# Convolution taps of keys and values that read PSUM, with overlapping halves and ScalarE's copy as the first tap

### What does this kernel compute?

```python
h = rmsnorm(h_res, norm1_g[l])
proj = h @ w_in[l]
(fq, fk, fv, f_logit, gq, gk, gv, b_logit, a_logit, gz, gate_logit) = jnp.split(proj, IN_SPLIT, axis=-1)
...
qkv = jax.nn.silu(causal_dwconv(jnp.concatenate([gq, gk, gv], axis=-1), gdn_conv_w[l]))   # 4 taps, per channel
gq, gk, gv = jnp.split(qkv.astype(f32), 3, axis=-1)
```

### Which lines change?

The taps of VectorE read the two PSUM banks instead of a copy in SBUF. For that each half of a k or v unit is computed with the four tokens ahead of it (`HALO`), so its matmuls have 268 columns instead of 264, and `h_hi` and `h_lo` have four zero columns in front. ScalarE's instruction out of PSUM now multiplies by the tap of the current token and writes `conv_out`; VectorE adds the other three. The pair of banks is free when VectorE's last tap is done.

```diff
-                h_hi = sb(window, "h_hi", [P, KD, L], F32R)
-                h_lo = sb(window, "h_lo", [P, KD, L], F32R)
+                h_hi = sb(window, "h_hi", [P, KD, HALO + L], F32R)
+                h_lo = sb(window, "h_lo", [P, KD, HALO + L], F32R)
...
+        def wide_pair(a):
+            return ps[:, 2 * a:2 * a + 2, 0:HALO + HL]
...
+        def wait_taken(engine, u):
+            if u in GDN_OF:
+                engine.wait_ge(sem("conv"), (GDN_OF[u] + 1) * (GDN_TAPS - 1))
+            else:
+                engine.wait_ge(sem("taken"), sum(n not in GDN_OF for n in range(u + 1)))
...
-                        mm = nc.tensor.matmul(out[:, half, :], a(s, k), x[:, k, half * HL:(half + 1) * HL],
+                        mm = nc.tensor.matmul(out[:, half, :], a(s, k),
+                                              x[:, k, HALO - halo + half * HL:HALO + (half + 1) * HL],
                                               start=start and n == 0, stop=stop and n == 2)
...
             def kv(u, part):
                 if part == 0:
                     pe.wait_ge(sem("w_lo"), u + 1)
                     if u >= 2:
-                        pe.wait_ge(TAKEN[u % 2], u // 2)
+                        wait_taken(pe, u - 2)
                 for k in range(part * KD // 4, (part + 1) * KD // 4):
-                    mm = split_products(pair(u % 2), UNIT_PARTS, u % 2, k, k == 0, k == KD - 1)
+                    out, halo = (wide_pair(u % 2), HALO) if u in GDN_OF else (pair(u % 2), 0)
+                    mm = split_products(out, UNIT_PARTS, u % 2, k, k == 0, k == KD - 1, halo)
...
             def take(u):                                        (ScalarE)
                 what, j = KV[u]
                 act.wait_ge(sem("kv_done"), u + 1)
+                if u in GDN_OF:
+                    b = GDN_OF[u]
+                    if b == 0:
+                        act.wait_ge(sem("taps_halved"), 1)
+                    if b >= 2:
+                        act.wait_ge(sem("woven"), b - 1)
+                    nc.scalar.activation(halves(conv_out[:, b % 2, :]), wide_pair(u % 2)[:, :, HALO:], ACT.Copy,
+                                         scale=param("gdn_taps", b * GDN_TAPS + GDN_TAPS - 1)).then_inc(sem("first_tap"), 1)
+                    return
...
-                    elif b >= 2:
-                        act.wait_ge(sem("conv"), (b - 1) * GDN_TAPS)
-                nc.scalar.copy(halves(dst), pair(u % 2)).then_inc(TAKEN[u % 2], 1)
+                nc.scalar.copy(halves(dst), pair(u % 2)).then_inc(sem("taken"), 1)
...
             def take(u):                                        (VectorE)
-                dve.wait_ge(TAKEN[u % 2], u // 2 + 1)
-                taps(b, range(0, GDN_TAPS // 2))
+                dve.wait_ge(sem("first_tap"), b + 1)
+                taps(b, range(1, GDN_TAPS - 1))
             def take_rest(u):
                 if u in GDN_OF:
-                    taps(GDN_OF[u], range(GDN_TAPS // 2, GDN_TAPS))
+                    taps(GDN_OF[u], range(GDN_TAPS - 1, GDN_TAPS))
             def taps(b, some):
+                u = b if b < HEADS else b - HEADS + FIRST_V
                 for i in some:
                     at = GDN_TAPS - 1 - i
                     tap = param("gdn_taps", b * GDN_TAPS + at)
-                    src = conv_in[:, b % 2, at:at + L]
-                    if i == 0:
-                        nc.vector.tensor_scalar(conv_out[:, b % 2, :], src, tap, None, ALU.mult
-                                                ).then_inc(sem("conv"), 1)
-                    else:
-                        dve.wait_ge(sem("conv"), b * GDN_TAPS + i)
-                        nc.vector.scalar_tensor_tensor(conv_out[:, b % 2, :], src, tap, conv_out[:, b % 2, :],
-                                                       ALU.mult, ALU.add).then_inc(sem("conv"), 1)
+                    src = wide_pair(u % 2)[:, :, HALO - i:HALO - i + HL]
+                    if i > 1:
+                        dve.wait_ge(sem("conv"), b * (GDN_TAPS - 1) + i - 1)
+                    nc.vector.scalar_tensor_tensor(halves(conv_out[:, b % 2, :]), src, tap,
+                                                   halves(conv_out[:, b % 2, :]), ALU.mult, ALU.add
+                                                   ).then_inc(sem("conv"), 1)
```

More of the change, by code:

```diff
@@ L72 @@
 FIRST_FK, FIRST_FV = HEADS, 2 * HEADS + FOX_BLOCKS
+FIRST_V = HEADS + FOX_BLOCKS
 OWN_UNITS = ([("fq", b) for b in range(FOX_BLOCKS)] + [("gq", j) for j in range(HEADS)]
@@ L80 @@
         + [("up", n) for n in range(2 * FF_BLOCKS)] + [("down", n) for n in range(FF_BLOCKS)])
+HALO = 4
 RING = 6
@@ L286, in build_trunk @@
             with ExitStack() as window:
-                h_hi = sb(window, "h_hi", [P, KD, L], F32R)
-                h_lo = sb(window, "h_lo", [P, KD, L], F32R)
+                h_hi = sb(window, "h_hi", [P, KD, HALO + L], F32R)
+                h_lo = sb(window, "h_lo", [P, KD, HALO + L], F32R)
                 w_hi = sb(window, "w_hi", [P, 2, UNIT], F32R)
                 w_lo = sb(window, "w_lo", [P, 2, UNIT], F32R)
-                conv_in = sb(window, "conv_in", [P, 2, GDN_TAPS - 1 + L])
+                fv_in = sb(window, "fv_in", [P, 2, L])
                 work = sb(window, "work", [P, 2, L])
@@ L396, in build_trunk @@
         SIDE_READY, SIDE_FREE = sem("side_ready"), sem("side_free")
-        TAKEN = [sem("taken0"), sem("taken1")]
+        def wait_taken(engine, u):
[3 more added lines that the diff above has]
+                engine.wait_ge(sem("taken"), sum(n not in GDN_OF for n in range(u + 1)))
         UNIT_USED = sem("unit_used")
@@ L412, in input_low @@
             engine.wait_ge(sem("n1_hi"), k + 1)
-            ops.tensor_tensor(h_lo[:, k, :], h32[:, k % 2, :], h_hi[:, k, :].bitcast(F32), ALU.subtract
+            ops.tensor_tensor(h_lo[:, k, HALO:], h32[:, k % 2, :], h_hi[:, k, HALO:].bitcast(F32), ALU.subtract
                               ).then_inc(sem(f"n1_lo{k % 2}"), 1)
@@ L591, in _, with split_products @@
         def _(pe):
-            def split_products(out, w, s, k, start, stop):
+            def split_products(out, w, s, k, start, stop, halo=0):
                 hi, lo = w
@@ L624, in first @@
                 pe.wait_ge(sem("small_lo"), 1)
+                pe.wait_ge(sem("pads"), 1)
                 pe.wait_ge(sem("w_lo"), 1)
@@ L630, in first @@
                         logits.then_inc(SIDE_READY, 1)
-                    mm = split_products(pair(0), UNIT_PARTS, 0, k, k == 0, k == KD - 1)
+                    mm = split_products(wide_pair(0), UNIT_PARTS, 0, k, k == 0, k == KD - 1, HALO)
                 mm.then_inc(sem("kv_done"), 1)
@@ L740, in turn_v @@
                 u = FIRST_FV + b
-                pe.wait_ge(TAKEN[u % 2], u // 2 + 1)
+                wait_taken(pe, u)
                 for t in range(NT):
                     mm = nc.tensor.transpose(ps[0:T, 6 + t // 3, (t % 3) * P:(t % 3 + 1) * P],
-                                             conv_in[:, b % 2, GDN_TAPS - 1 + t * T:GDN_TAPS - 1 + (t + 1) * T],
+                                             fv_in[:, b % 2, t * T:(t + 1) * T],
                                              const("ident"))
@@ L794, in _ @@
             pe.wait_ge(SIDE_FREE, SIDE_NO[("fk_norm", FOX_BLOCKS - 1)] + 1)
-            for s in range(2):
-                pe.wait_ge(TAKEN[s], len(KV) // 2)
+            for u in range(len(KV) - 2, len(KV)):
+                wait_taken(pe, u)
             pe.wait_ge(sem("nf_split"), 2)
@@ L1059, in first @@
                     nc.scalar.copy(h_own[:, k, :], h32[:, k % 2, QI0:])
-                    nc.scalar.copy(h_hi[:, k, :], h32[:, k % 2, :]).then_inc(sem("n1_hi"), 1)
+                    nc.scalar.copy(h_hi[:, k, HALO:], h32[:, k % 2, :]).then_inc(sem("n1_hi"), 1)
                 act.wait_ge(sem("selects_loaded"), 16)
@@ L1094, in take @@
                 else:
-                    b = GDN_OF.get(u, 2 * HEADS + j)
-                    dst = conv_in[:, b % 2, GDN_TAPS - 1:]
-                    if what == "fv" and j >= 2:
+                    dst = fv_in[:, j % 2, :]
+                    if j >= 2:
                         act.wait_ge(SIDE_READY, SIDE_NO[("turn_v", j - 2)] + 1)
-                    elif b >= 2:
-                        act.wait_ge(sem("conv"), (b - 1) * GDN_TAPS)
-                nc.scalar.copy(halves(dst), pair(u % 2)).then_inc(TAKEN[u % 2], 1)
+                nc.scalar.copy(halves(dst), pair(u % 2)).then_inc(sem("taken"), 1)
             def silu(b):
-                act.wait_ge(sem("conv"), (b + 1) * GDN_TAPS)
+                act.wait_ge(sem("conv"), (b + 1) * (GDN_TAPS - 1))
                 if b:
@@ L1117, in fk_sq @@
                     u = FIRST_FK + b
-                    act.wait_ge(TAKEN[u % 2], u // 2 + 1)
+                    wait_taken(act, u)
                     if b < 2:
@@ L1347, in first @@
             def first(_):
+                nc.vector.memset(h_hi[:, :, 0:HALO].bitcast(F32), 0.0)
```

(12 more changed lines are left out.)

### What did one profiled run look like?

The page is one execution under the profiler, slowest core; times in us unless marked ns, Lnnn a source line. Parts: engine busy times, 40 slices in busy tenths (PEclk is TensorE's granted clock), DMA queues, the critical chain, the costliest instruction groups (busy, mean ns, idle before and its releaser), DMA issues.

```text
span 581.0 us, 9630 instructions; the slowest of 8 cores (571.8 to 581.0 us)
## 1 busy us (share of the span) xinstructions
PE 503.2 (87%) x3900; PEld 443.9 (76%) x3900; DVE 399.8 (69%) x665; ACT 222.3 (38%) x365; POOL 198.6 (34%) x141
## 2 busy tenths in 40 slices
PE   0399998998999989999669799999998997788986
PEld 0299997998989989999547688999898754444543
DVE  2865896883177766679977442599406399999995
ACT  3554415332543424421013312111221585756651
POOL 1742221313112212239870020000013395565674
PEclk9999999999989999999877855799898998988989
DMA  8906342544433434434000640300498999978200
GB/s 227 306 3 180 111 142 87 135 120 135 133 122 109 147 88 148 127 107 146 11 8 27 190 134 20 127 2 1 146 324 287 296 333 329 320 240 252 117 0 19
DMA packets 32160, 83.59 MB, mean 144 GB/s; under 512 B 12067, under 2 KB 12067, under 8 KB 32117
## 3 DMA queue, kind: packets, MB, share of 16 engines
q1 hardware_dynamic: 26072, 80.55, 44.0%
q10 hardware_dynamic: 5693, 1.15, 1.1%
q0 software_dynamic: 352, 1.28, 0.8%
HBM read 81.62 MB, written 1.36 MB: 143 GB/s over the span
## 4 chain that ended last, share of the span: by engine, by line
PE 43%; DVE 41%; issue 6%; ACT 5%; DMA 4%; ACTq 0%; SPq 0%; DVEq 0%; POOLq 0%
PE ps L597 11%; DVE mlp_lo L478 7%; PE ps L947 7%; DVE conv_out L1479 5%; PE ps L646 4%; DVE ff_conv L1791 4%; DVE ff_u_lo L1811 3%; DVE tanh_out L445 2%; PE ps L878 2%; DVE conv_out L449 2%; PE ps L902 2%; PE ps L851 2%; PE ps L860 2%; DVE ff_conv L1788 2%; PE ps L913 2%
## 5 line engine op out<-in xcount | busy, mean ns | idle before, releaser
L552 POOL TENSOR_TENSOR w_lo<-ring,w_hi 128x1024 fp32r<-128x1024 f32 x24 | 59.0, 2461 | 154.2 <-ACT w_hi L1039 154.0
L597 PE MATMUL ps<-h_hi,w_hi 128*128 128x264 f32 x384 | 83.0, 298 | 4.1 <-POOL w_lo L552 4.1
L597 PE MATMUL ps<-h_lo,w_hi 128*128 128x264 f32 x384 | 78.8, 287 | 0.0
L597 PE MATMUL ps<-h_hi,w_lo 128*128 128x264 f32 x384 | 78.8, 287 | 0.0
L646 PE MATMUL ps<-h_own,ring 128*128 128x66 f32 (+1 forms) x576 | 68.1, 272 | 0.0
L646 PEld LDWEIGHTS ps<-h_own,ring 128*128 128x128 f32 x576 | 67.3, 192 | 0.0
L597 PEld LDWEIGHTS ps<-h_hi,w_hi 128*128 128x128 f32 x384 | 61.3, 192 | 5.3 <-POOL w_lo L552 4.4
L478 POOL TENSOR_TENSOR mlp_lo<-ring,mlp_hi 128x1024 fp32r<-128x1024 f32 x10 | 25.7, 2569 | 103.8 <-ACT mlp_hi L1299 103.8
L597 PEld LDWEIGHTS ps<-h_lo,w_hi 128*128 128x128 f32 x384 | 60.3, 190 | 0.0
L597 PEld LDWEIGHTS ps<-h_hi,w_lo 128*128 128x128 f32 x384 | 60.3, 191 | 0.0
L1479 DVE SCALAR_TENSOR_TENSOR conv_out<-conv_in,prm,conv_out 128x528 f32<-128x528 f32 x48 | 47.7, 994 | 1.5
(11 more groups left out here) (278 smaller groups left out, 1090.1 us busy)
## 6 DMA issues: line engine op xcount, KB each, us to landing
ring<-in_w_units SPq DMA_DIRECT2D x86, 512.0 KB, 5.3
late<-in_w_units SPq DMA_DIRECT2D x8, 2048.0 KB, 10.6
m_mem<-in_w_units SPq DMA_DIRECT2D x4, 2048.0 KB, 10.0
v_mem<-in_w_units SPq DMA_DIRECT2D x4, 1536.0 KB, 10.7
x_in<-in_x_t SPq DMA_DIRECT2D x4, 528.0 KB, 8.9
x_t_blocks<-tri_solved SPq DMA_DIRECT2D x6, 96.0 KB, 3.8
sel_raw<-in_selects POOLq DMA_DIRECT2D x1, 512.0 KB, 10.8
small_raw<-in_w_small SPq DMA_DIRECT2D x1, 384.0 KB, 11.4
```

The lines of the kernel that those rows point to most:

```text
L552: nc.gpsimd.tensor_tensor(w_lo[:, u % 2, :], ring[:, slot, :], w_hi[:, u % 2, :].bitcast(F32), ALU.subtract).then_inc(sem("w_lo"), 1)
L597: mm = nc.tensor.matmul(out[:, half, :], a(s, k), x[:, k, half * HL:(half + 1) * HL], start=start and n == 0, stop=stop and n == 2)
```

### What were the times without the change?

| | before |
|---|---|
| median of 3 runs | 582.04 us (581.59 to 582.23) |
| the profiled execution | 582.9 us, span 581.0 us on its slowest core |
| spans of the 8 cores | 571.8 to 581.0 us |
| TensorE matmul busy | 503.2 us (87%) |
| VectorE busy | 399.8 us (69%) |
| ScalarE busy | 222.3 us (38%) |
| GpSimd busy | 198.6 us (34%) |
| chain that ended last | PE 43%, DVE 41%, issue 6%, ACT 5%, DMA 4% |

### Did it help?

The edit saved 1.1% of the run time.

| | before | changed |
|---|---|---|
| median | 581.82 us (580.85 to 582.23, 4 runs) | 574.93 us (574.51 to 576.92, 4 runs) |
| ratio | | 0.9891, 95% interval 0.9864 to 0.9917 |
| span of the profiled execution | 581.0 us | 572.5 us |
| VectorE busy | 399.8 us | 372.4 us |
| TensorE matmul busy | 503.2 us | 505.6 us |

The account below looks back on a forecast made before the run. TensorE, nearly full while the units run from about 27 to 250 us, was taken as the bound. About 5 us of its idle time won, less 1.4 us of columns, gave 3.6 us less: 578.4 us, range 574.5 to 582.5.

Parts of the forecast that it names:

- VectorE's relief: While the units run, VectorE loses 12.6 us of first taps and 11 us on the other 48: about 24 us.
- stalls might come back in other instructions: On VectorE, some of the about 24 us of relief may return as stalls of other instructions; no size given.
- TensorE's idle time: While the units run, about 5 us can be won from TensorE's three largest waits: 2.6, 2.3 and 1.3 us.
- wait of 2.6 us: TensorE's largest wait while the units run, naming GpSimd; half of it was counted as won.
- The added columns: Four more columns in each of the 48 matmuls of 16 units cost TensorE 1.4 us.
- The step that fell short: Over the units, about 5 us of TensorE's idle time won against 1.4 us of columns: about 3.6 us less.
- The plain shift behind the units: After the units, the rest of the kernel just moves earlier, leaving about 3.6 us less in all.
- The way to the other side: In the units, banks free only after VectorE's third tap; 2 to 3 us of TensorE waits, about 586 us; slower: 0.15.

### Why was the prediction right, and its size too small?

The forecast was 578.4 us, 3.6 us less, with a range of 574.5 to 582.5; the kernel took 574.93, 6.9 us less.

**Main cause.** Taps that read SBUF stalled behind GpSimd's `w_lo` subtraction, and taps that read PSUM don't. Before, 9 of the 64 taps of each core took over 1 us; all 9 began while GpSimd formed a `w_lo`, and no tap that began then was quick. In the changed kernel 17 of 48 taps began then, and none took over 0.78 us. With ScalarE's copy and its first tap both in place and VectorE adding the other three taps, the kernel took 580.68 us with taps from SBUF and 576.07 with taps from PSUM, the four more columns included. All four taps on VectorE from PSUM gave 575.2 us, as good as the change; taps left on SBUF, with the first moved to ScalarE, gave 580.68, within the noise of no change. The order makes the two meet: ScalarE's copy out of PSUM, which started VectorE's taps, stands right ahead of its cast of `w_hi`, which starts GpSimd. In the second unit of the kernel before the copy began at 47.63 us, the cast at 48.13, GpSimd at 49.25, and the tap that began at 49.60 took 2.78 us.

The Trainium skill, page "SBUF — State Buffer", section "Who interferes with whom", says that a VectorE instruction with two SBUF inputs contends with a GpSimd instruction that reads SBUF, because the second input comes through an interface that the two share. The trace agrees: the tap with both tensors in SBUF reached 2.8 us, and with one of them in PSUM none of 48 took over 0.771 us. That covers six of the nine long taps; the other three were first taps, with a single tensor in SBUF, and took up to 2.58 us at a median of 0.50.

**VectorE's relief** was sized at about 24 us, 12.6 of first taps and 11 of stalls. VectorE's busy time fell by 27.4 us (399.8 to 372.4). The first taps gave their 12.6 and the other taps 11.1 (47.7 to 36.6): they came down to 763 ns, where 762 had been expected. That stalls might come back in other instructions was allowed for: those behind the tanh of the keys went from a mean of 707 to 763 ns, 0.4 us in all. But others shrank more: the subtraction that writes `nf_hl` went from 2.9 to 0.7 us, and one operation on `m_mem` from 2.5 to 0.4 us; both had begun while GpSimd was at work. On ScalarE the instruction that took over the first tap grew from a median of 584 to 701 ns, where the same size had been expected.

**TensorE's idle time** was to give back about 5 us: half of a wait of 2.6 us that names GpSimd, all of one of 2.3 us for `tok`, and most of one of 1.3 us. Between 44.6 and 236 us the eight cores had 8.4 to 9.8 us without a matmul before, and 3.6 us after: 5.1 us on most cores. The sum came out, its parts didn't, so luck had a share: the first wait went whole, 0.9 us of the second stayed, the third went, and the smaller waits that the forecast left aside nearly cancel.

**The added columns** were sized at 1.4 us. With 264 columns in the changed kernel VectorE reached its reciprocal of `own_root`, near the end of the value units, 1.4 us earlier.

**The step that fell short** is the net of 3.6 us, 5 us of idle time less 1.4 us of columns. At that reciprocal 6.0 us were won (243.2 to 237.2 us). The step took TensorE's idle time for all that TensorE lost, and left out the clock. Before, on seven of the eight cores, the granted clock fell behind the wait of 2.6 us, to 0.83 to 0.91 between 100 and 110 us; with the 10 us ahead of that (0.92 to 1.00) this is worth 1.7 us at full clock. After, it was 1.00 there on all eight cores. 5.1 plus 1.7 less 1.4 is 5.4 us of the 6.0; the last 0.6 stays open.

Up to the end of the key units this slow stretch hid waiting and cost nothing of its own. The one core that ran at 1.00 from 90 to 130 us was idle 1.1 us longer than most between 44.6 and 236 us instead, and VectorE reached its copy of `tok`, at the end of the key units, no earlier there: at 132.4 us, against 132.0 to 133.6 on the others. What set the pace there was VectorE, and TensorE's idle time showed only a part of it. Among the value units the clock did cost time: from that copy to the reciprocal the five cores of the kernel before with a granted clock of 1.00 between 127 and 236 us took 110.6 to 110.7 us, the three with 0.97 or 0.98 took 111.7 to 113.2. The other 0.9 us of the 6.9 came behind the units and is not larger than the scatter of the runs (580.85 to 582.23 and 574.51 to 576.92); nothing here settles it.

**The plain shift behind the units** held within that scatter: 6.0 us near the end of the value units were 6.9 us at the end.

**The way to the other side**, that TensorE would wait for the third tap because PSUM comes free later, didn't come: the changed kernel shows no such wait on any core. It is real, though. With 1.5 us of dead VectorE work ahead of the taps in each unit TensorE waited 0.9 us for a tap, and its waits for `work` grew from 1.5 to 5.0 us; that kernel took 581.67 us.

**What stays open** is how the two halves of the change share the first part of the gain. Up to the end of the key units the first tap moved alone brought 3.4 of the 4.6 us, and the four taps from PSUM on VectorE brought 4.4: either is nearly enough there. VectorE then has time to spare there, since 1.5 us of dead work in each of the eight key units cost nothing up to that point (127.8 against 127.7 us). Among the value units only the reading of PSUM helped.

### What carries over to other kernels?

An operation of VectorE whose longest cases are far above its median may be blocked, not slow, as the taps were here (2.78 us at a median of 0.77): lay its long cases over GpSimd's timeline before counting its busy time, and see whether one operand can stay in PSUM. Read the gain of a relieved engine from what the bounding engine gets back, its idle time and also the clock that it was granted behind those gaps. A relief is worth something only where the bounding engine waits: the same 1.5 us of dead VectorE work in each unit cost nothing among the key units and 5.8 us among the value units (115.3 against 109.5), with TensorE's lower clock on five of the eight cores in it.

### What did the runs show of the hardware that was not expected?

- After waits of TensorE of 1.3 to 2.6 us a part of the stretch was often granted the lower of its two clock levels, 1.2 instead of 2.4 GHz. With the first tap moved alone, the window from 150 to 170 us, with a wait of 2.1 us, had a mean of 0.92, and 0.50 from 167 to 170 us; with dead copies on ScalarE, the taps from PSUM and only 0.75 us idle the same window had 1.00. Not always: before, the wait of 2.6 us was followed by 1.00 on one core and by 0.83 to 0.91 between 100 and 110 us on the other seven, and the wait of 1.3 us by 0.83 to 0.87 between 170 and 180 us on three cores and by 1.00 on five. The eight cores of the kernel before, with different drops, were spread over 4.2 us when they reached the reciprocal of `own_root` (242.6 to 246.8); those of the changed kernel over 0.8 us (236.8 to 237.6).
- Reading PSUM isn't faster in itself. The first tap, a multiplication with one tensor, took 496 ns at the median from SBUF and 760 ns from PSUM; the page "VectorE: DVE Perf Modes" of the Trainium skill, section "Why PSUM operands drop a tier", says that a faster mode of VectorE needs both SBUF read ports, and that PSUM has one. The trace agrees in direction. It won nevertheless: with its stalls the mean from SBUF was 787 ns, against 754 from PSUM.
- A stalled tap ends after GpSimd, not with it. On all eight cores the long taps with two tensors in SBUF ended 0.56 to 0.58 us after GpSimd's instruction, before and with the first tap moved alone, and the long first taps of the kernel before, with one tensor, 0.28 to 0.30 us after it. So a stall takes more than the rest of GpSimd's instruction.
